# Two-layer encoder: the last row tile's stores on ScalarE's queue, and the order of the routing's top-k rounds

## The diff under test

The last row tile's two stores are issued by ScalarE right after it has normalized the rows, `h_rows` first, and SyncE skips them. The sample's affinities are turned after the sixth of eight steps of the tenth projection group, not after that group, and ScalarE copies them out ahead of its next table load and mean square. The sample's rounds move: round 0 comes before the second residual of the fifth tile, rounds 1 to 4 within the sixth tile, rounds 5 to 7 before the last tile's affinity; before, rounds 6 and 7 stood behind it, and round 7 behind the prompt's.

```diff
--- before.py
+++ after.py
@@ -866,6 +866,7 @@
                         sp.wait_ge(out_mm.sem, out_mm.at(l, 11))
                         for n in range(3):
                             load_pair_m(l * NE, n)
+                        continue
                     sp.wait_ge(r2_normed.sem, r2_normed.at(l, i))
                     sp.dma_start(x_acc[t * P:(t + 1) * P, :], X2[:, t, :]).then_inc(x_out.sem, 16)
                     sp.dma_start(h_rows[t * P:(t + 1) * P, :], H2[:, i % 2, :]).then_inc(h_out[i % 2].sem, 16)
@@ -1385,13 +1386,19 @@
 
                     act.activation(H2[:, t % 2, :], H2[:, t % 2, :], ACT.Copy, scale=row_rt[:, t % 2:t % 2 + 1])\
                        .then_inc(r2_normed.sem, 1)
+                    if t == NT - 1:
+                        act.wait_ge(r2_normed.sem, r2_normed.at(l, t))
+                        act.dma_start(h_rows[TILES[t] * P:(TILES[t] + 1) * P, :], H2[:, t % 2, :])\
+                           .then_inc(h_out[t % 2].sem, 16)
+                        act.dma_start(x_acc[TILES[t] * P:(TILES[t] + 1) * P, :], X2[:, TILES[t], :])\
+                           .then_inc(x_out.sem, 16)
+                    if t == NSAMPLE - 1:
+                        act.wait_ge(aff_t.sem, aff_t.at(l, 0))
+                        act.activation(affT[:, SEQS[1][0] * P:NTOK], bank[7][0:NE, :], ACT.Copy).then_inc(aff_ev.sem, 1)
                     if t + 1 < NT:
                         act.preload_act_table(ACT.Sqrt)
                     if t + 2 < NT:
                         mean_square(t + 1)
-                    if t == NSAMPLE - 1:
-                        act.wait_ge(aff_t.sem, aff_t.at(l, 0))
-                        act.activation(affT[:, SEQS[1][0] * P:NTOK], bank[7][0:NE, :], ACT.Copy).then_inc(aff_ev.sem, 1)
 
                 for pos in range(AHEAD):
                     hi_moe(l, 0, pos)
@@ -1964,28 +1971,31 @@
                 for i in range(NT):
                     if i == 2:
                         affinity(0)
+                    if i == NSAMPLE + 1:
+                        best8(1, 1)
                     if i >= 1:
                         inverse_root(i - 1)
                     if i == NSAMPLE + 1:
-                        dve.wait_ge(aff_ev.sem, aff_ev.at(l, 0))
-                        best8(1, 0)
-                        best8(1, 1)
+                        best8(1, 2)
                     residual(2 * i)
                     if i == NSAMPLE + 1:
-                        best8(1, 2)
                         best8(1, 3)
                     if i >= 2:
                         affinity(i - 1)
+                    if i == NSAMPLE:
+                        dve.wait_ge(aff_ev.sem, aff_ev.at(l, 0))
+                        best8(1, 0)
+                    if i == NSAMPLE + 1:
+                        best8(1, 4)
                     residual(2 * i + 1)
-                best8(1, 4)
+                best8(1, 5)
                 inverse_root(NT - 1)
-                best8(1, 5)
+                best8(1, 6)
+                best8(1, 7)
                 affinity(NT - 1)
-                best8(1, 6)
                 affinities_in(0)
                 for r in range(CAPS[0] // 8):
                     best8(0, r)
-                best8(1, 7)
                 dve.tensor_copy(idf[:, 0:CAPS[0]], idu[:, 0:CAPS[0]])
                 dve.tensor_scalar(idf[:, CAPS[0]:CAP], idu[:, CAPS[0]:CAP], float(SEQS[1][0] * P), None, ALU.add)
                 dve.drain().then_inc(top_done.sem, 1)
@@ -2353,9 +2363,12 @@
                     route(i - 1)
                     if i == NT - 1:
                         turn_h(i, (0,))
-                    project(2 * i + 1, 4, KD)
                     if i == NSAMPLE:
+                        project(2 * i + 1, 4, 6)
                         turn_affinities(1)
+                        project(2 * i + 1, 6, KD)
+                    else:
+                        project(2 * i + 1, 4, KD)
                 route(NT - 1, (0,))
                 turn_h(NT - 1, (1,))
                 route(NT - 1, (1,))
```

## The program it belongs to

```python
x = x + merged @ w_out[l]
h = rms_norm(x, norm2_g[l])
# per sequence of n tokens; cap = 2 * n // 16: 32 for the prompt, 64 for the sample
aff = softmax(h @ w_router[l])           # 16 experts
gate, idx = top_k(aff.T, cap)            # each expert chooses its tokens
xs = h[idx]
gu = einsum('ecd,edf->ecf', xs, w_gate_up[l])
y = einsum('ecf,efd->ecd', silu(gu[..., :1024]) * gu[..., 1024:], w_down[l]) * gate[..., None]
x = x + zeros_like(x).at[idx].add(y)
```

## Where the time went without the edit

| what | value |
|---|---|
| median of 3 runs | 3201.79 us (3201.77 to 3202.45) |
| profiled execution: its span | 3201.5 us |
| TensorE busy | 3042.5 us (95%) |
| VectorE busy | 2147.9 us (67%) |
| ScalarE busy | 1961.3 us (61%) |
| DMA, mean over the span | 196 GB/s |
| share of the chain that ended last: TensorE, VectorE, ScalarE, DMA | 80%, 8%, 4%, 3% |
| second layer: the last store of `h_rows` in the chain | 13.40 us from 2603.56 |
| second layer: first expert product | 2624.90 |

### Its profile

The page is one execution under the profiler, slowest core; times in us unless marked ns, Lnnn a source line. Parts: engine busy times, 40 slices in busy tenths (PEclk is TensorE's granted clock), DMA queues, the critical chain, the costliest instruction groups (busy, mean ns, idle before and its releaser), DMA issues.

```text
span 3201.5 us, 47512 instructions
## 1 busy us (share of the span) xinstructions
PE 3042.5 (95%) x17028; PEld 2456.5 (77%) x17028; DVE 2147.9 (67%) x3034; ACT 1961.3 (61%) x3104; POOL 421.8 (13%) x516
## 2 busy tenths in 40 slices
PE   7999999899997999999999999999999969999997
PEld 7978888777886677777699888887778857777775
DVE  4465555765564888888846655557746568888886
ACT  4366555656444777777744656555654447777775
POOL 0011011111230111111000211111113101111110
PEclk9999999999998999999999999999999979999999
DMA  6212111123624999999941121112236259999996
GB/s 222 68 57 73 53 49 45 62 80 109 240 109 163 369 379 388 389 380 387 345 146 52 57 72 52 51 47 79 76 136 246 83 219 379 389 380 387 389 384 239
DMA packets 265540, 626.51 MB, mean 196 GB/s; under 512 B 15009, under 2 KB 86689, under 8 KB 265281
## 3 DMA queue, kind: packets, MB, share of 16 engines
q1 hardware_dynamic: 257904, 595.18, 50.2%
q0 software_dynamic: 7472, 29.17, 3.6%
HBM read 564.54 MB, written 66.06 MB: 197 GB/s over the span
## 4 chain that ended last, share of the span: by engine, by line
PE 80%; DVE 8%; ACT 4%; DMA 3%; issue 2%; POOL 1%; DVEq 1%; ACTq 0%; SPq 0%; POOLq 0%
PE bank L2044 17%; PE bank L2046 17%; PE bank L2045 17%; PE bank L2104 12%; PE bank L2135 3%; PE bank L2127 3%; PE bank L2154 2%; PE bank L2155 2%; PE bank L2244 1%; PE bank L2371 1%; PE bank L2246 1%; DVE PL L1729 1%; POOL PR L906 1%; DMA h_rows<-H 1%; PE bank L2124 1%
## 5 line engine op out<-in xcount | busy, mean ns | idle before, releaser
L1476 DVE TENSOR_TENSOR mlo<-mraw,wlo 128x2048 fp32r<-128x2048 f32 x160 | 366.0, 2288 | 125.6 <-ACT wlo L998 123.0
L2045 PE MATMUL bank<-mlo,xsT_hi 128*96 128x512 f32 x1024 | 403.1, 394 | 0.0
L2104 PE MATMUL bank<-hT_hi,whi 128*128 128x512 f32 (+1 forms) x1024 | 368.3, 360 | 8.9 <-ACT fgs L992 8.3
L906 POOL TENSOR_SCALAR PR<-PR,prec 128x256 f32<-128x256 f32 (+2 forms) x336 | 191.6, 570 | 1362.2 <-DVE prec L1755 1362.2
L998 ACT ACTIVATE wlo<-mraw 128x2048 fp32r<-128x2048 f32 x160 | 305.0, 1911 | 97.8 <-DMA mraw<-in_w_gate_up_dram 77.3
L2104 PE MATMUL bank<-hT_hi,wlo 128*128 128x512 f32 (+1 forms) x1024 | 358.4, 350 | 0.0
L2104 PE MATMUL bank<-hT_lo,whi 128*128 128x512 f32 (+1 forms) x1024 | 353.8, 345 | 0.0
L1476 DVE TENSOR_TENSOR mlo<-mraw,whi 128x2048 fp32r<-128x2048 f32 x128 | 290.1, 2288 | 32.0 <-ACT whi L998 20.3
L1167 ACT ACTIVATE PH<-bank 128x256 fp32r<-128x256 f32 (+2 forms) x336 | 158.9, 473 | 201.7 <-PE bank L2155 108.3
L1712 DVE TENSOR_REDUCE nmax<-bank 128x1 f32<-128x512 f32 (+1 forms) x240 | 135.3, 564 | 207.3 <-PE bank L2127 155.0
L2044 PE MATMUL bank<-whi,hT_hi 128*128 128x256 f32 (+1 forms) x960 | 273.2, 285 | 1.2 <-DVE hT_lo L1488 0.7
(11 more groups left out here) (320 smaller groups left out, 7674.0 us busy)
## 6 DMA issues: line engine op xcount, KB each, us to landing
mraw<-in_w_gate_up_dram SPq DMA_DIRECT2D x128, 2048.0 KB, 11.8
mraw_d<-in_w_down_dram SPq DMA_DIRECT2D x96, 1024.0 KB, 16.4
wraw<-in_w_in_dram SPq DMA_DIRECT2D x50, 1024.0 KB, 5.8
mraw<-in_w_down_dram SPq DMA_DIRECT2D x32, 1024.0 KB, 16.8
G<-g_cols SPq DMA_DIRECT2D x16, 1536.0 KB, 9.7
g_cols<-fgs SPq DMA_DIRECT2D x64, 256.0 KB, 2.0
mw_raw<-in_w_branch_dram SPq DMA_DIRECT2D x14, 1024.0 KB, 5.2
o_raw<-o_rows SPq DMA_DIRECT2D x6, 1536.0 KB, 8.6
```

The lines of the kernel that those rows point to most:

```text
L906: pool.tensor_scalar(PR[:, u % 3, 0:n], PR[:, u % 3, 0:n], prec[:, u % 4:u % 4 + 1], 1.0, ALU.mult, ALU.mult).then_inc(p_norm.sem, 1)
L1476: dve.tensor_tensor(m_lo(pos), m_raw(pos), m_hi(pos), ALU.subtract)\
L2045: pe.matmul(out, lhs_hi, rhs_lo, start=False, stop=False)
L2104: ins = pe.matmul(gate_banks[i % 2][:, 0:n], lhs, rhs, start=m == 0, stop=m == 3 * KD - 1)
```

## Measured

| what | before | after |
|---|---|---|
| median of 7 runs each, same chips | 3204.04 us (3201.77 to 3207.16) | 3195.23 us (3194.70 to 3196.14) |
| span of the profiled execution | 3201.5 us | 3193.3 us |
| gap to the first expert product, first layer | 32.38 us | 28.68 us |
| gap to the first expert product, second layer | 32.53 us | 28.68 us |

The account below looks back on a forecast made before the run. It took the wait before each layer's experts, through the last tile's store behind three weight loads, as the bound: first product 4.4 us earlier per layer, two layers, 3201.8 - 8.8 = 3193.0 us, range 3186.5 to 3199.0.

Parts of the forecast that it names:

- The main cause: Between dense stage and experts: last tile's normalized-rows store takes 13.20 us behind three 2 MB weight loads on the same queue.
- a gather issued 2.4 us later than forecast: Gather of expert 0's tokens, before the first expert product: forecast to start about 1031 us, 6 us earlier.
- down near 1029: Last tile's two stores, off the weight loads' queue: both landed near 1029 us if two queues share the transfer engines about equally.
- That the selection of the tokens then ends last, and the gather waits for it: Token selection before the gather: indices near 1030 us instead of 1032.48, after the stores; gather then starts about 1031.
- The rounds' other effect, weight loads about 1 us earlier: Weight loads before the experts: tile five's affinity, and with it the loads, comes earlier, taking 1 us off the third chunk's delay.
- ScalarE's split of the third weight chunk, starting near 1035.5: On ScalarE before copying gathered rows: 1.9 us from near 1035.5, about 3 us later from shared transfer, less 1 us.
- The forecast landing of the gather, 1036: Gather of expert 0's tokens: starts about 1031 us and lands near 1036; it took 4.30 us before.
- The first expert product at 1039.8, 4.4 us earlier per layer: TensorE's expert start: after third chunk's split, copies and remainders, near 1039.8 instead of 1044.23 us; both layers gain 4.4 us.
- The way to slower: Eight sample rounds delay last tile's affinity on VectorE by 2 us, stores land with weights: near 3206 us; slower by over 0.2%: 0.04.
- nothing computes: Between the dense stage and the experts of each layer: nothing computes; the wait runs through the last tile's normalized-rows store.

## Review

### Why the prediction was right

Times of one layer are of the first where nothing else is said. The prediction forecast 8.8 us less by taking the last tile's stores out of the line behind the weight loads, 6 MB of them, of which 4 MB were still to come when the store was issued: before the change ScalarE began to split the first chunk at 1022.72 us, and the store was issued at 1022.69. The median fell from 3204.04 to 3195.23 us, ratio 0.9974 (0.9964 to 0.9983). That this is 8.8 us to the tenth is in part luck: the interval allows 5.4 to 11.5 us, and the time from the last output projection product of a layer to its first expert product, where the change acts, lost 7.55 us in the two layers together. The time forecast, 3193.0 us, was counted from three runs at 3201.8 and lies 2.2 us under the measured one. The main cause is the one named: the last store, which ended 13.2 us after its issue before, ends 9.6 us after it now, and the first expert product follows the last projection product by 28.7 us instead of 32.4 and 32.5. With the stores moved alone that time shrank by 2.8 and 3.1 us in the two layers (ratio 0.9978); with the rounds moved alone by 1.3 and 2.5 us (ratio 0.9990). Steps on the way missed. The largest, a gather issued 2.4 us later than forecast, cost only 0.7 us of the forecast gain in the first layer and 0.55 in the second, because the forecast let ScalarE's split of the third weight chunk hold the start for most of that time anyway.

- **Both stores "down near 1029", by an even split between two queues: missed by 3.4 us.** The last store landed at 1032.44. The even split that it assumed was right once the stores moved: 1.07 MB of loads and 1.00 MB of stores in 5 us. What it put at nothing is the wait for the first packet: 3.5 us in which the loads moved 1.26 MB and the stores nothing. With the third load held until the stores had landed, that wait was the same and only the sharing behind it went away. With no loads in flight the same stores began within 1.1 us, and the last was down 3.6 us after its issue. On the split, the Trainium skill's page "DMA: Bandwidth & Descriptors" (section "Queues, rings and completion order") says that each transfer engine takes turns between the queues it has work for, packet by packet; the 52.4% and 48.9% of these 5 us agree, the 3.5 us before them show only one queue at work.
- **That the selection of the tokens then ends last, and the gather waits for it: wrong.** The indices came when forecast, at 1029.85 for about 1030, but the store landed 2.6 us after them, and the gather was issued at 1033.44, not 1031. With the rounds moved alone the indices were there 4.9 us ahead of the store, so the two sample rounds taken from the selection's tail bought nothing by that way. Beside the moved stores they bought a little: with the stores moved alone the indices came 20.78 and 20.82 us after the last projection product in the two layers, and in the whole change the store lands 20.35 and 20.65 us after it, so indices left where they were would have held the gather some 0.4 and 0.2 us longer, by estimate from these figures.
- **The rounds' other effect, weight loads about 1 us earlier: counted, and larger.** The fifth tile's affinity, and so the weight loads behind its stores, come 1.36 us earlier against the projection (0.42 instead of 1.78 us after the last product's start). That is what the rounds are worth by themselves. The gains of the stores alone and of the rounds alone add up to 4.1 and 5.6 us, more than the 3.7 and 3.85 of the whole, so they overlap.
- **ScalarE's split of the third weight chunk, starting near 1035.5: right, to 0.1 us; that it ends last: not quite.** It ran from 1035.49 to 1037.40, and the gathered rows landed at 1037.82. The gather's later start put it 0.4 us behind. With the gather no longer made to wait for the last store of the residual rows, the third chunk did end last in the first layer, and the first expert product came only 0.8 and 1.4 us earlier than in the whole change: the two limits lie that close together. The forecast landing of the gather, 1036, doesn't follow from its own rows (1031 and 4.30 us give 1035.3), but no term of the sum uses it.
- **The first expert product at 1039.8, 4.4 us earlier per layer: it came at 1040.77, and 3.70 and 3.85 us earlier against the last projection product.** Both layers kept what they gained to the end, as forecast; the last 0.65 us of the span's 8.2 are not accounted for.
- **The way to slower**, that the eight rounds delay the last tile's affinity by 2 us and the stores land only with the weights: it did not come. That affinity began 8.40 us after the last projection product started, and 8.50 before, and the last store landed 3 us before ScalarE could start on the third chunk (1032.44, 1035.49).
- **That "nothing computes" where the change acts** holds for TensorE's products alone: VectorE ran rounds of the selection there until 1031.3 us before the change, as the forecast's own sum has it.

### What to carry to other kernels

A short store that the next stage waits for should not be issued behind bulk loads on the same queue; another queue lets it pass, but here at half the rate and after a first 3.5 us in which it did not move, so its landing under load must be read from a run and not worked out from its size. When the order of work on an engine changes, look at which transfers its results release: here the rounds, moved alone, paid through the loads that went out 1.36 us earlier, not through the chain that they shortened. Holding back loads to clear the way for the store cost more than it gave: with the third load held until the stores had landed, the store took 6.6 us instead of 9.6, and the first expert product came 2.4 to 3.1 us later. A wait that is taken away is worth no more than its distance to the next one: behind the store stood ScalarE's split of the third weight chunk, and with the gather no longer made to wait for the store the first expert product came only 0.8 and 1.4 us earlier.

### What was not expected of the hardware

A store issued on ScalarE's queue while loads of 2 MB were in flight on SyncE's moved its first packet 3.5 to 3.9 us later, in both layers of all four kernels that do this; with none in flight, 0.9 us later. The third of these loads makes no difference to it: held back until the stores had landed, it left the wait at 3.6 and 3.5 us. Nor does the store have to wait until the load that is moving has landed: with the stores moved alone, their queue had moved 0.28 MB by 1027.3 us, and ScalarE waited for the second load until 1028.60. Where the extra 3 us or so are spent isn't shown: the loads' own bytes kept moving, at 1.26 MB in 3.5 us. The gather of 96 rows (0.39 MB) took 4.3 us with no load in flight, 4.4 us when issued 1.4 us before the third load's last packet, 6.0 us when issued 3.7 us before it, and 8.3 us when that load started with it.

The Trainium skill's page "DMA: Bandwidth & Descriptors" (section "Issuing engines are not separate DMA queues") says that issuing from several engines only saves the sequencer's issue time. For the bandwidth these runs agree: 52.4% and 48.9% of the same engines. For the time of one transfer they differ, and the measurement decides: the last store ended 13.2 us after its issue in the loads' queue and, with the stores moved alone, 10.4 us after it in another, and the first expert product came 2.8 and 3.1 us earlier, where issuing the two stores takes a sequencer 0.8 us; the ratio was 0.9978.
